# A fixed first expert in a mixture-of-experts stage: its weights issued ahead of the routing, and the other experts in a new order of sizes

## The chip, the cores and the metric

The kernel runs on one core of one Trainium2 chip. The metric is the device time of one execution in microseconds (us). The kernel before takes 1392.49 us, the median of three runs (1391.41 to 1393.52).

## What is computed

A two-layer decoder trunk on 264 rows of 1024 values (256 rows of a new sequence and 8 single rows that continue older ones), all in 32-bit floats. The first layer is a state-space and gating mixer with a dense feed-forward part, the second a convolution module, and last a mixture of experts, which is where the change lies:

```python
def moe_swiglu(h, router, wg, wu, wd):
    logits = (h @ router).astype(jnp.float32)
    top_v, top_i = lax.top_k(logits, TOP_K)              # 2 of 8 experts for each row
    gates = jax.nn.softmax(top_v, axis=-1)
    out = jnp.zeros_like(h)
    for e in range(N_EXPERTS):
        gate_e = jnp.sum(jnp.where(top_i == e, gates, 0.0), axis=-1)[..., None].astype(h.dtype)
        out = out + gate_e * swiglu(h, wg[e], wu[e], wd[e])
    return out
```

Each expert has three matrices of 1024 x 2816, 34.6 MB together. With the reference's inputs the eight experts get 43, 50, 83, 76, 50, 60, 58 and 108 rows.

## The kernel before

**Items.** The mixture runs as eight items, one expert each. Each item has room for a fixed number of rows, its slots: `SEQ_CAP` (line 29) gives 128, 64, 96, 64, 96, 96, 64, 64 in this order, and `SEQ_RANK` (line 28) says which expert goes where, by its place among the experts sorted by their number of rows: the fullest first, then the fifth, the second, the sixth and so on. Rows that find no slot would be worked off in extra rounds of eight items; with these inputs there are none. Seven items are written out, the eighth is a loop that runs once.

**Pieces and the ring.** The weights of an expert come in 24 pieces (`piece_table`, line 45): four blocks of the inner dimension, the first of 2 units and three of 3 units, each with four gate and up pieces and two down pieces. A unit is 512 KB, so a piece has 1 or 1.5 MB and an expert 66 units. SBUF has a ring of 33 units: 13 pieces, half an expert. Pieces 13 to 23 of an expert lie where its pieces 0 to 12 lay. SyncE (SP) issues all pieces in the order in which TensorE uses them (`expert`, line 556); ahead of each it waits until the pieces that lay there are used up (`free`, line 562), which TensorE counts in the semaphore `w_used`. Piece 8 of an expert, for example, needs the pieces up to 20 of the expert before. In items of 64 and 128 slots TensorE counts each piece, in items of 96 slots (which go through the weights as 64 and 32 rows) each pair.

**The order of work of an item** (`moe_item`, line 2151, `up` 2165, `up_mid` 2183, `down` 2225): up block 0, up block 1, down block 0, up 2, up 3, down 1, 2 and 3. Between these stand short steps: the gates' table is turned (2108, for items after one of 96 slots 2119 too), the activations are turned (2221, 2218), the result of the item before is scattered to the sum in three blocks (2136 after 96 slots, 2144 after 128, 2147 after 64), and the rows of the next item, which GpSimd fetches by an indirect DMA (733), are turned in (2099).

**Routing.** After the last row of the router, VectorE ranks the logits, TensorE counts each row's place in its expert (the tile `pos`, lines 2061 to 2068), VectorE sorts the experts (1504 to 1512), writes their order for SP (1513, `ord_ready`), makes the table of slots (1517 to 1520) and the selection of the first item's rows (`select`, 1523 to 1529). TensorE then turns the input rows (2070) and gathers the first item's rows with this selection (`gather`, 2074), and ScalarE (1001) and VectorE (1572) copy the halves to SBUF. VectorE does its copy only after the gates' arithmetic (1531 to 1567). SP waits for `ord_ready` (605), reads the number of the first expert and only then issues its pieces.

Of the kernel before, what the change touches and what calls it, by code (L numbers as in the profile page):

```python
# [7 lines left out]
ALU = mybir.AluOpType  # L8
# [3 lines left out]
P = 128  # L12
# [5 lines left out]
BLK = 3  # L18
# [8 lines left out]
EXP = 8  # L27
SEQ_RANK = (0, 4, 1, 5, 2, 3, 6, 7)
SEQ_CAP = (128, 64, 96, 64, 96, 96, 64, 64)
REPS = {64: 1, 96: 2, 128: 2}  # L30
STATIC = 7
# [13 lines left out]
def piece_table():  # L45

    units = [0] * PIECES
    for k, (b0, b1) in enumerate(DBLK):
        for n in list(range(UP_ORDER[k], UP_ORDER[k] + 4)) + [DOWN_ORDER[k], DOWN_ORDER[k] + 1]:
            units[n] = b1 - b0  # L50
    at, starts = 0, []
    for n in range(PIECES):
        starts.append(at % RING_UNITS)
        at += units[n]
    assert starts[RING_PIECES] == 0 and at == 2 * RING_UNITS
    before = [range(RING_PIECES, PIECES) if n < RING_PIECES else range(RING_PIECES) for n in range(PIECES)]
    last = [max(m for m in before[n] if starts[m] < starts[n] + units[n] and starts[n] < starts[m] + units[m])
            for n in range(PIECES)]
    slots = list(range(RING_PIECES))
    for n in range(RING_PIECES, PIECES):  # L60
        slots.append(min(m for m in range(RING_PIECES) if last[m] >= n and m not in slots[RING_PIECES:]))
        assert slots[n] <= last[n]
    return units, starts, last, slots


UNITS, STARTS, LAST_OVER, PIECE_SLOT = piece_table()
GATE_DONE = (3, 7, 13, 17)
UP_DONE = (4, 8, 14, 18)
# [147 lines left out]
def build(nc, i, o):  # L216
# [5 lines left out]
    with ctx:  # L222
# [5 lines left out]
        def sem(name):  # L228

            if name not in sems:  # L230
                sems[name] = ctx.enter_context(nc.semaphore(name))
            return sems[name]
# [29 lines left out]
        def reg(at, n):  # L262
            return region[:, at:at + n]
# [113 lines left out]
        cmp1 = rt[:, 192:384]  # L377
        cmp2 = rt[:, 384:576]
        ltm = reg(20544, 64)
        valid = reg(20608, 3)  # L380
# [34 lines left out]
        def filled(eng, name):  # L415

            eng.wait_ge(sem("psum_full"), NUM[name] + 1)
# [24 lines left out]
        for n in range(3):  # L442
            arrived[f"w_small{n}"] += 64
        PIECE_SEMS = [(name, arrived[name]) for name in sorted(arrived)]
        PIECE_SEMS += [(f"mw{s}", 0) for s in range(len(PIECE_SEMS), RING_PIECES)]

        def piece_cols(at):

            n = 1024 * UNITS[at]
            if STARTS[at] >= BIG_UNITS:  # L450
                return region[:, 0:n]
            return big[:, 1024 * STARTS[at]:1024 * STARTS[at] + n]
# [18 lines left out]
        def _(sp):  # L471
# [83 lines left out]

            def expert(e, seq, begun=True):

                g = i["moe_w_gate"][0, bass.ds(e, 1)].rearrange("a (c p) n -> p (a c) n", p=P)
                u = i["moe_w_up"][0, bass.ds(e, 1)].rearrange("a (c p) n -> p (a c) n", p=P)
                d = i["moe_w_down"][0, bass.ds(e, 1)].rearrange("a (b p) n -> p (a b) n", p=P)  # L560

                def free(at):

                    if at >= RING_PIECES:
                        sp.wait_ge(sem("w_used"), seq * PIECES + (LAST_OVER[at] + 1))
                    elif begun:
                        sp.wait_ge(sem("w_used"), seq * PIECES + (LAST_OVER[at] + 1 - PIECES))
                    elif at == 11:
                        filled(sp, ("xt2", 5))
                    elif at == RING_PIECES - 1:  # L570
                        sp.wait_ge(sem("t_full4"), 1)
                        sp.wait_ge(sem("t_full5"), 1)
                        sp.wait_ge(sem("hrows_stored"), 48)

                def load_up(n, k):

                    for j in range(2):
                        for m, w in ((0, g), (1, u)):
                            at = n + 2 * j + m
                            free(at)  # L580
                            dst = piece_cols(at).rearrange("p (c n) -> p c n", c=4)
                            first = 256 * DBLK[k][0]
                            sp.dma_start(dst, w[:, 4 * j:4 * j + 4, first:first + 2 * WIDE[k]]).then_inc(
                                sem(PIECE_SEMS[PIECE_SLOT[at]][0]), 32)

                def load_down(n, k):

                    b0, b1 = DBLK[k]
                    for r in range(2):
                        free(n + r)  # L590
                        dst = piece_cols(n + r).rearrange("p (b n) -> p b n", b=b1 - b0)
                        first = 2 * b0 + r * (b1 - b0)
                        sp.dma_start(dst, d[:, first:first + b1 - b0, :]).then_inc(  # L593
                            sem(PIECE_SEMS[PIECE_SLOT[n + r]][0]), 32)

                load_up(0, 0)
                load_up(4, 1)
                load_down(8, 0)
                load_up(10, 2)
                load_up(14, 3)  # L600
                load_down(18, 1)
                load_down(20, 2)
                load_down(22, 3)

            sp.wait_ge(sem("ord_ready"), 1)

            def chosen(s):
                return sp.value_load(tint[0:1, s], min_val=0, max_val=EXP - 1)

            expert(chosen(slice(2, 3)), 0, False)  # L610
            with sp.Fori(1, EXP) as s:
# [143 lines left out]
        def _(act):  # L755
# [237 lines left out]
            for k in range(BLK):  # L993
                act.dma_start(hrows[P * k:P * k + ROWS[k], :], htok[0:ROWS[k], k, :]).then_inc(sem("hrows_stored"), 16)
            act.wait_ge(sem("gate_diff"), 1)
            a.activation(gt12[:, 0:3], v12[:, 0:3], ACT.Exp).then_inc(sem("gate_exp"), 1)

            def moe_xg(cap, n4):
# [67 lines left out]

            moe_xg(SEQ_CAP[0], 0)
            for s in range(STATIC):
                moe_item(s, 0)
# [23 lines left out]
        def _(dve):  # L1093
# [3 lines left out]
            def then(ins):  # L1097

                order[0] += 1
                ins.then_inc(sem("dve_step"), 1)  # L1100
                dve.wait_ge(sem("dve_step"), order[0])
# [365 lines left out]
            for c in range(DC):  # L1467
# [35 lines left out]
            ej = lambda ap: ap.rearrange("p (e j) -> p e j", e=EXP)  # L1503
            then(v.scalar_tensor_tensor(out=key, in0=tile("pos")[:, 24:32], scalar=8.0, in1=eidx, op0=ALU.mult,
                                        op1=ALU.subtract))
            v.scalar_tensor_tensor(out=posm, in0=tile("pos")[:, 0:24], scalar=1000.0, in1=mask, op0=ALU.add,
                                   op1=ALU.mult).then_inc(sem("pos_ready"), 1)
            then(v.tensor_tensor(ej(pt1[:, 0:64]), k8a(key), k8b(key), ALU.is_gt))
            then(v.tensor_reduce(rank8, ej(pt1[:, 0:64]), AX.X, ALU.add))
# [5 lines left out]
            pe4 = bc(ej(perm), 1, [P, BLK, EXP, EXP])  # L1515
            dve.wait_ge(sem("pos_ready"), 1)
            then(v.tensor_tensor(pk, pe4, bc(k8(posm), 2, [P, BLK, EXP, EXP]), ALU.mult))
# [4 lines left out]

            def select(cap, at):

                for b in range(BLK):
                    ins = v.tensor_scalar(Sel[:, b, 0:cap], iota[:, 0:cap], ptab[:, b, at], None, ALU.is_equal)
                ins.then_inc(sem("sel_ready"), 1)

            select(SEQ_CAP[0], slice(0, 1))
            v.tensor_copy(cnt, tile("pos")[:, 24:32]).then_inc(sem("pos_ready"), 1)  # L1530
            then(v.tensor_tensor(tmp24, L, m1, ALU.mult))
# [5 lines left out]
            then(v.memset(gtab.rearrange("p k n -> p (k n)"), 0.0))  # L1537
            dve.wait_ge(sem("pos_ready"), 2)
            then(v.tensor_tensor(ej(pt1[:, 0:64]), ej(perm), k8a(cnt), ALU.mult))
# [27 lines left out]
            reach()  # L1567

            def moe_xg(cap, n5):

                dve.wait_ge(sem("t_full5"), n5 + 1)
                v.tensor_copy(xg[:, 4:8, 0:cap], psum[5][:, 0:4 * cap].rearrange("p (c j) -> p c j", c=4)).then_inc(
                    sem("t_free5"), 1)

# [27 lines left out]
            def moe_item(s, t):  # L1602
# [42 lines left out]
                ins.then_inc(sem("selg_ready"), 1)  # L1645
                select(SEQ_CAP[min(s + 2, EXP - 1)], slice(s + 2, s + 3) if s < STATIC else bass.ds(t + EXP + 1, 1))
                multiply(1)
# [11 lines left out]

            dve.wait_ge(sem("acc_ready"), 6)  # L1660
            moe_xg(SEQ_CAP[0], 0)
            dve.wait_ge(sem("t_full4"), 1)
            select(SEQ_CAP[1], slice(1, 2))
            for s in range(STATIC):
# [678 lines left out]
```

## Time and profile before

| what | value |
|---|---|
| runs, median of 3 | 1392.49 us |
| profiled execution | 1397.93 us, its span 1396.2 us |
| TensorE busy | 1335.8 us, 96% of the span |
| VectorE, ScalarE, GpSimd busy | 371.4, 177.9, 61.4 us |
| read from HBM | 372.41 MB |
| granted TensorE clock, mean | 0.986 |

Times in the profile are counted from the start of the span. Line numbers are those of the kernel before. The mixture's first matmul starts at 672.32 us.

### The profile page before, as it was taken

What the parts mean: (1) busy time and instruction counts of PE and PEld (TensorE: products, weight loads), DVE (VectorE), ACT (ScalarE), POOL (GpSimd) and SP (SyncE); (2) the same over time, 40 slices, a digit from 0 to 9 for tenths busy, and PEclk for the clock granted to TensorE, in tenths of its full rate; (3) what the DMA queues carried; (4) which work ended last, traced back from release to release, by engine and by line L of the source; (5) the groups of instructions that cost most, each with busy time, mean ns of one, the idle gap of its engine ahead of it and who ended that gap; (6) DMA issues with size and microseconds to landing.
All of it is one profiled execution on the core that took longest, in us unless ns stands there. A gap on an engine that the chain in (4) does not pass through costs nothing.

```text
span 1396.2 us, 18086 instructions
## 1 busy us (share of the span) xinstructions
PE 1335.8 (96%) x7651; PEld 850.7 (61%) x7651; DVE 371.4 (27%) x825; ACT 177.9 (13%) x376; POOL 61.4 (4%) x87
## 2 busy tenths in 40 slices
PE   6999998999999999989999999999999999999976
PEld 5888887888888888758755434334343343344432
DVE  3535885421111017933200011101111011010102
ACT  1231424010001001042100000010000100000002
POOL 2003210000000102000000000000000000000000
PEclk9999999999999999999999999999999999999998
DMA  8536722564546333410999999999999999999993
GB/s 263 205 123 234 265 91 91 181 202 127 177 148 212 98 121 121 128 43 16 358 402 402 402 398 399 393 402 394 405 391 402 403 392 404 387 393 403 391 404 157
DMA packets 169666, 381.48 MB, mean 273 GB/s; under 512 B 7660, under 2 KB 63516, under 8 KB 169530
## 3 DMA queue, kind: packets, MB, share of 16 engines
q1 hardware_dynamic: 161571, 358.96, 69.3%
q0 software_dynamic: 3184, 11.40, 2.7%
q10 hardware_dynamic: 4834, 9.99, 2.2%
q8 instruction: 61, 1.00, 0.3%
q14 instruction: 16, 0.13, 0.0%
HBM read 372.41 MB, written 9.01 MB: 273 GB/s over the span
## 4 chain that ended last, share of the span: by engine, by line
PE 88%; DMA 6%; SPq 2%; DVE 2%; ACT 1%; issue 1%; ACTq 0%; DVEq 0%
PE ps L1711 34%; PE ps L2179 15%; PE ps L2244 11%; PE ps L2194 8%; PE ps L2204 4%; DMA big<-in_moe_w_up_dram 3%; PE ps L1937 3%; PE ps L2255 2%; DMA region<-in_moe_w_down_dram 1%; PE ps L2000 1%; SPq L593 1%; PE ps L2136 1%; PE ps L2147 1%; PE ps L2221 1%; DMA big<-in_w_in_even_dram 1%
## 5 line engine op out<-in xcount | busy, mean ns | idle before, releaser
L1711 PE MATMUL ps<-big 128*128 128x264 f32 x1376 | 314.6, 391 | 4.1 <-DMA big<-in_w_in_even_dram 4.1
L1711 PEld LDWEIGHTS ps<-big 128*128 128x128 f32 x1376 | 264.3, 193 | 50.6 <-DMA big<-in_w_in_even_dram 4.2
L2179 PE MATMUL ps<-big,region 128*64 128x384 f32 (+3 forms) x1200 | 219.6, 462 | 10.8 <-DMA big<-in_moe_w_up_dram 7.0
L2179 PEld LDWEIGHTS ps<-big,region 128*64 128x64 f32 (+1 forms) x1200 | 114.3, 148 | 111.6 <-issue 65.3
L1711 PE MATMUL ps<-region,big 128*128 128x264 f32 x704 | 160.0, 390 | 3.7 <-ACT region L965 3.7
L2244 PE MATMUL ps<-big,region 128*64 128x512 f32 (+1 forms) x608 | 154.6, 598 | 2.6 <-DMA big<-in_moe_w_down_dram 2.1
L1711 PEld LDWEIGHTS ps<-region,big 128*128 128x128 f32 x704 | 134.5, 192 | 27.2 <-issue 4.1
L2194 PE MATMUL ps<-big,region 128*64 128x384 f32 (+1 forms) x720 | 111.7, 461 | 2.8 <-DMA big<-in_moe_w_gate_dram 1.5
L2244 PEld LDWEIGHTS ps<-big,region 128*64 128x64 f32 (+1 forms) x608 | 49.8, 143 | 93.1 <-issue 89.0
L2194 PEld LDWEIGHTS ps<-big,region 128*64 128x64 f32 x720 | 51.4, 137 | 60.0 <-issue 47.9
L1626 DVE TENSOR_TENSOR region<-region,ps 128x384 f32<-128x384 f32 (+1 forms) x24 | 12.2, 520 | 231.7 <-PE ps L2179 231.7
L1025 ACT ACTIVATE region<-ps 128x384 f32<-128x384 f32 (+1 forms) x36 | 16.2, 463 | 378.0 <-PE ps L2179 229.3
L2204 PE MATMUL ps<-big,region 128*32 128x384 f32 (+1 forms) x720 | 61.7, 461 | 0.0
L1615 DVE TENSOR_TENSOR region<-region,ps 128x384 f32<-128x384 f32 (+1 forms) x12 | 6.3, 522 | 140.2 <-PE ps L2194 140.2
L2204 PEld LDWEIGHTS ps<-big,region 128*32 128x32 f32 x720 | 22.2, 109 | 31.7 <-issue 28.6
L1415 DVE SCALAR_TENSOR_TENSOR region<-region,par 128x256 f32<-128x256 f32 x90 | 38.8, 482 | 1.0
L1937 PE MATMUL ps<-region,big 128*128 128x264 f32 x160 | 35.8, 386 | 0.0
L733 POOL DMA_INDIRECT region<-hrows,rowidx x8 | 7.4, 923 | 644.9 <-DVE rowidx L1580 356.4
L1937 PEld LDWEIGHTS ps<-region,big 128*128 128x128 f32 x160 | 30.4, 190 | 5.2
L1358 DVE TENSOR_TENSOR big<-big,ps 128x264 f32<-128x264 f32 x16 | 6.9, 429 | 99.9 <-PE ps L1711 70.0
L767 ACT ACTIVATE region<-big 128x264 f32<-128x264 f32 x32 | 12.8, 419 | 148.2 <-DVE big L1358 114.6
L2255 PE MATMUL ps<-big,region 128*32 128x512 f32 x228 | 30.8, 597 | 0.0
(373 smaller groups left out, 1017.3 us busy)
## 6 DMA issues: line engine op xcount, KB each, us to landing
big<-in_moe_w_up_dram SPq DMA_DIRECT2D x48, 1536.0 KB
big<-in_moe_w_gate_dram SPq DMA_DIRECT2D x40, 1536.0 KB
big<-in_moe_w_down_dram SPq DMA_DIRECT2D x40, 1536.0 KB
big<-in_w_in_even_dram SPq DMA_DIRECT2D x10, 2048.0 KB
big<-in_moe_w_gate_dram SPq DMA_DIRECT2D x16, 1024.0 KB
big<-in_moe_w_up_dram SPq DMA_DIRECT2D x16, 1024.0 KB
big<-in_moe_w_down_dram SPq DMA_DIRECT2D x16, 1024.0 KB
region<-in_moe_w_gate_dram SPq DMA_DIRECT2D x8, 1536.0 KB
```

The costliest lines, as they stand in the source:

```text
L593: sp.dma_start(dst, d[:, first:first + b1 - b0, :]).then_inc(sem(PIECE_SEMS[PIECE_SLOT[n + r]][0]), 32)
L1025: ins = a.activation(sgm[n % 2][:, 0:WIDE[k]], psum[r if reps == 2 else k % 2][:, 0:WIDE[k]], ACT.Silu)
L1415: ins = v.scalar_tensor_tensor(out=dst, in0=ca[:, c, k:k + TP], scalar=col("conf_dw_w", 8 * k + c), in1=dst, op0=ALU.mult, op1=ALU.add)
L1711: ins = mm(ps[:, 0:T], w[:, c, cols:cols + P], src[:, c, :], start=c == 0, stop=c == nk - 1)
L1937: ins = mm(ps[:, 0:T], w[:, c, P * (n % 2):P * (n % 2) + P], mix[:, c, :], start=c == DC, stop=c == DC - 1)
L2000: ins = mm(ps[CB * j:CB * (j + 1), 0:TP], tapw[:, n, gr, j, :], rep[n][:, j, 4 * gr:4 * gr + TP], start=gr == 0, stop=gr == TG - 1)
L2136: ins = mm(psum[4 + h][:, :], turned[rows, P * b:P * b + P], ysb[rows, at:at + 512], start=m == 0, stop=m == 1)
L2179: ins = mm(out, xg[:, 4 * j + c, 0:cap], w[:, c, r, :], start=j + c == 0, stop=j + c == 4)
L2194: ins = mm(psum[m][64 * r:64 * r + 64, 0:WIDE[k]], xg[:, 4 * j + c, 0:64], w[:, c, r, :], start=j + c == 0, stop=j + c == 4)
L2204: ins = mm(psum[2 + k % 2][at:at + 32, 0:WIDE[k]], xg[:, 4 * j + c, 64:96], ws[m][:, c, r, :], start=j + c == 0, stop=j + c == 4)
L2244: ins = mm(out, lhsT, w[:, b - b0, 512 * h:512 * (h + 1)], start=b + r == 0, stop=b + r == 11)
L2255: ins = mm(psum[7][at:at + 32, :], hT32[:, b, r, :], ws[r][:, b - b0, 512 * h:512 * (h + 1)], start=b == 0, stop=b == 10)
```

## The change

Expert 0 is always the first item, and that item has 96 slots. Its sort key is set to a value above all others. The other seven are sorted as before, by their number of rows, and run in the order of sizes 64, 64, 128, 96, 96, 64, 64. SP issues the first 13 pieces of expert 0 straight after the convolution's loads, each as soon as what lay at its place has been used, in an order of their own (`EARLY`), and its other pieces by `w_used`. It waits for `ord_ready` only then. VectorE selects expert 0's rows from its own column of the places, ahead of the sort, and copies its half of the gathered rows ahead of the gates' arithmetic; ScalarE does the gates' exponential after its own copy. The order of the pieces, the ring and the work of an item stay.

```diff
-SEQ_RANK = (0, 4, 1, 5, 2, 3, 6, 7)
-SEQ_CAP = (128, 64, 96, 64, 96, 96, 64, 64)
+FIRST_EXPERT = 0
+SEQ_RANK = (0, 4, 5, 1, 2, 3, 6, 7)
+SEQ_CAP = (96, 64, 64, 128, 96, 96, 64, 64)
...
+EARLY = (0, 1, 10, 8, 2, 7, 9, 3, 4, 5, 6, 11, 12)
+EARLY_WAIT = {0: ("cg", 7), 8: ("cg", 5), 2: ("taps", 3), 7: ("taps", 5), 9: ("taps", 6), 3: ("w2", 3), 5: ("w2", 7),
+              11: ("xt2", 5)}
...
+            def first_expert():
+
+                of = weights_of(slice(FIRST_EXPERT, FIRST_EXPERT + 1))
+                for at in EARLY:
+                    if at in EARLY_WAIT:
+                        filled(sp, EARLY_WAIT[at])
+                    if at == RING_PIECES - 1:
                         sp.wait_ge(sem("t_full4"), 1)
                         sp.wait_ge(sem("t_full5"), 1)
                         sp.wait_ge(sem("hrows_stored"), 48)
...
+                    load_piece(of, at)
+                for at in range(RING_PIECES, PIECES):
+                    sp.wait_ge(sem("w_used"), LAST_OVER[at] + 1)
+                    load_piece(of, at)
...
+            first_expert()
             sp.wait_ge(sem("ord_ready"), 1)
...
-            act.wait_ge(sem("gate_diff"), 1)
-            a.activation(gt12[:, 0:3], v12[:, 0:3], ACT.Exp).then_inc(sem("gate_exp"), 1)
...
             moe_xg(SEQ_CAP[0], 0)
+            act.wait_ge(sem("gate_diff"), 1)
+            a.activation(gt12[:, 0:3], v12[:, 0:3], ACT.Exp).then_inc(sem("gate_exp"), 1)
...
+            dve.wait_ge(sem("pos_ready"), 1)
+            v.tensor_copy(cnt, tile("pos")[:, 24:32]).then_inc(sem("pos_ready"), 1)
+            then(v.tensor_scalar(pos0, k8(posm)[:, :, FIRST_EXPERT], -1000.0, None, ALU.add))
...
+            select(SEQ_CAP[0], lambda b: pos0[:, b:b + 1])
+            dve.wait_ge(sem("pos_ready"), 2)
+            then(v.scalar_tensor_tensor(out=key, in0=cnt, scalar=8.0, in1=eidx, op0=ALU.mult, op1=ALU.subtract))
+            then(v.memset(key[:, FIRST_EXPERT:FIRST_EXPERT + 1], 1e6))
...
+            dve.wait_ge(sem("acc_ready"), 6)
+            moe_xg(SEQ_CAP[0], 0)
             then(v.tensor_tensor(tmp24, L, m1, ALU.mult))
...
+            dve.wait_ge(sem("crw_stored"), 32)
             dve.wait_ge(sem("t_full4"), 1)
-            select(SEQ_CAP[1], slice(1, 2))
+            select(SEQ_CAP[1], slot_of(slice(1, 2)))
```

`load_piece` issues one piece by its number, with the destination, the source and the semaphore as before; `weights_of` gives the views of an expert's three matrices.

## Rows read from the trace of the kernel before

**Rows 1.** The page, 40 equal slices of 34.9 us: DMA busy in tenths, GB/s.

```profile
DMA  8536722564546333410999999999999999999993
GB/s 263 205 123 234 265 91 91 181 202 127 177 148 212 98 121 121 128 43 16 358 402 402 402 398 399 393 402 394 405 391 402 403 392 404 387 393 403 391 404 157
```

**Rows 2.** Windows, one per item: length, busy of PE, PEld, DVE, ACT, POOL, clock, DMA, GB/s.

```profile
672.30:791.00 118.70, 117.79 (x382) 68.42 (x382) 5.69 (x16) 7.06 (x18) 1.04 (x1) 1.00 1.03 400
791.00:859.40 68.40, 67.09 (x387) 28.46 (x388) 9.39 (x20) 4.79 (x10) 0.95 (x1) 1.00 1.03 397
859.40:956.80 97.40, 96.56 (x743) 38.97 (x739) 11.93 (x27) 7.34 (x18) 0.91 (x1) 1.00 1.03 399
956.80:1025.90 69.10, 67.65 (x405) 29.23 (x403) 9.57 (x21) 4.79 (x10) 0.91 (x1) 1.00 1.03 399
1025.90:1127.00 101.10, 97.46 (x741) 38.23 (x737) 12.01 (x27) 7.45 (x18) 0.90 (x1) 1.00 1.03 399
1127.00:1227.70 100.70, 99.69 (x758) 39.38 (x754) 12.34 (x28) 7.35 (x18) 0.90 (x1) 1.00 1.02 394
1227.70:1297.00 69.30, 68.02 (x408) 29.31 (x406) 9.61 (x22) 4.91 (x11) 0.89 (x1) 1.00 1.03 398
1297.00:1382.00 85.00, 70.76 (x397) 30.33 (x393) 10.46 (x23) 6.53 (x13) 0.90 (x1) 0.98 0.91 353
```

**Rows 3.** Timeline of PE: matmuls that waited for a piece to land (item 5, item 8).

```profile
1040.94 2.80 PE L2194 MATMUL ps<-big,region 128*64 128x384 f32 x16 [0.27 <-DMA big<-in_moe_w_up_dram]
...
1315.32 4.24 PE L2179 MATMUL ps<-big,region 128*64 128x384 f32 x16 [2.55 <-DMA big<-in_moe_w_up_dram]
...
1376.13 2.79 PE L2244 MATMUL ps<-region 128*64 128x512 f32 x12 [0.91 <-DMA region<-in_moe_w_down_dram]
```

**Rows 4.** Timelines of SP, ACT, DVE and PE ahead of the first item.

```profile
664.12 0.50 SPq L583 DMA_DIRECT2D big<-in_moe_w_gate_dram  x1
...
661.84 2.49 ACT L990 ACTIVATE region<-ps 128x512 f32<-128x512 f32 x5 [0.25 <-PE ps L2042]
...
670.53 0.60 ACT L1001 ACTIVATE region<-ps 128x512 f32<-128x512 f32 x1 [3.30 <-PE ps L2084]
...
661.55 0.18 DVE L1506 SCALAR_TENSOR_TENSOR region<-ps,region 128x24 f32<-128x24 f32 x1
...
664.07 0.68 DVE L1526 TENSOR_SCALAR region<-iota,region 128x128 f32<-128x128 f32 x3
...
664.90 5.59 PE L2084 MATMUL ps<-region 128*128 128x128 f32 x48 [0.91 <-ACT region L990]
...
672.32 8.01 PE L2179 MATMUL ps<-big,region 128*128 128x256 f32 x36 [1.82 <-DMA big<-in_moe_w_gate_dram]
```

**Rows 5.** Window between the convolution's loads and the routing, columns as in rows 2.

```profile
600.00:650.00 50.00, 45.56 (x308) 36.10 (x301) 17.33 (x41) 16.42 (x33) 0.00 (x0) 0.97 0.02 4
```

**Rows 6.** Timeline of PE: one scatter block after 64, after 128 and after 96 slots.

```profile
1320.40 1.21 PE L2147 MATMUL ps<-region 64*128 64x512 f32 x4 [0.47 <-ACT region L1041]
...
814.18 1.98 PE L2144 MATMUL ps<-region 128*128 128x512 f32 x4
...
976.75 1.99 PE L2136 MATMUL ps<-region 64*128 64x512 f32 x8 [0.71 <-ACT region L1041]
```

**Rows 7.** Chain of waits and SP's timeline at the end of item 6 (96 slots), two windows.

```profile
1219.78 5.30 PE ps L2244 x24
1225.08 2.71 PE ps L2255 x24
...
1219.84 0.98 SPq L593 DMA_DIRECT2D big<-in_moe_w_down_dram  x2
...
1218.00:1222.00 4.00, 4.00 (x32) 1.14 (x24) 0.00 (x0) 0.00 (x0) 0.00 (x0) 1.00 0.81 299
1044.00:1048.00 4.00, 2.54 (x34) 0.86 (x28) 0.00 (x0) 0.00 (x0) 0.00 (x0) 1.00 1.03 344
```

**Rows 8.** The page, DMA issues: a small transfer, with its time from issue to landing.

```profile
spread<-region ACTq DMA_DIRECT2D x5, 143.5 KB, 2.4
```

More of the change, by code:

```diff
@@ L66 @@
 UNITS, STARTS, LAST_OVER, PIECE_SLOT = piece_table()
+PIECE_OF = {}
+for _k in range(4):
+    for _j in range(4):
+        PIECE_OF[UP_ORDER[_k] + _j] = (("gate", "up")[_j % 2], _k, _j // 2)
+    for _r in range(2):
+        PIECE_OF[DOWN_ORDER[_k] + _r] = ("down", _k, _r)
+EARLY = (0, 1, 10, 8, 2, 7, 9, 3, 4, 5, 6, 11, 12)
+EARLY_WAIT = {0: ("cg", 7), 8: ("cg", 5), 2: ("taps", 3), 7: ("taps", 5), 9: ("taps", 6), 3: ("w2", 3), 5: ("w2", 7),
+              11: ("xt2", 5)}
+SLOT_SEMS = ("w_slot0", "w_slot3", "mw2", "w_slot1", "w_small0", "w_slot2", "w_small1", "mw7", "mw8", "mw9", "mw10",
+             "w_small2", "mw12")
 GATE_DONE = (3, 7, 13, 17)
@@ L378, in build @@
         cmp2 = rt[:, 384:576]
+        pos0 = rt[:, 1328:1331]
         ltm = reg(20544, 64)
@@ L443, in build @@
             arrived[f"w_small{n}"] += 64
-        PIECE_SEMS = [(name, arrived[name]) for name in sorted(arrived)]
-        PIECE_SEMS += [(f"mw{s}", 0) for s in range(len(PIECE_SEMS), RING_PIECES)]
+        PIECE_SEMS = [(name, arrived.get(name, 0)) for name in SLOT_SEMS]
         def piece_cols(at):
@@ L554, in _, with weights_of, load_piece @@
                         sem(REP_SEMS[n][0]), 16)
[L556 to L570, printed above, removed]
+            def weights_of(e):
+                return {"gate": i["moe_w_gate"][0, e].rearrange("a (c p) n -> p (a c) n", p=P),
+                        "up": i["moe_w_up"][0, e].rearrange("a (c p) n -> p (a c) n", p=P),
+                        "down": i["moe_w_down"][0, e].rearrange("a (b p) n -> p (a b) n", p=P)}
+            def load_piece(of, at):
+                what, k, part = PIECE_OF[at]
+                b0, b1 = DBLK[k]
+                if what == "down":
+                    dst = piece_cols(at).rearrange("p (b n) -> p b n", b=b1 - b0)
+                    first = 2 * b0 + part * (b1 - b0)
+                    src = of[what][:, first:first + b1 - b0, :]
+                else:
+                    dst = piece_cols(at).rearrange("p (c n) -> p c n", c=4)
+                    src = of[what][:, 4 * part:4 * part + 4, 256 * b0:256 * b0 + 2 * WIDE[k]]
+                sp.dma_start(dst, src).then_inc(sem(PIECE_SEMS[PIECE_SLOT[at]][0]), 32)
+            def first_expert():
[4 more added lines that the diff above has]
+                    if at == RING_PIECES - 1:
                         sp.wait_ge(sem("t_full4"), 1)
@@ L573, in free, with expert @@
                         sp.wait_ge(sem("hrows_stored"), 48)
[L575 to L603, printed above, removed]
+                    load_piece(of, at)
+                for at in range(RING_PIECES, PIECES):
+                    sp.wait_ge(sem("w_used"), LAST_OVER[at] + 1)
+                    load_piece(of, at)
+            def expert(e, seq):
+                of = weights_of(bass.ds(e, 1))
+                for at in range(PIECES):
+                    if at >= RING_PIECES:
+                        sp.wait_ge(sem("w_used"), seq * PIECES + (LAST_OVER[at] + 1))
+                    else:
+                        sp.wait_ge(sem("w_used"), seq * PIECES + (LAST_OVER[at] + 1 - PIECES))
+                    load_piece(of, at)
+            first_expert()
             sp.wait_ge(sem("ord_ready"), 1)
@@ L608, in chosen @@
                 return sp.value_load(tint[0:1, s], min_val=0, max_val=EXP - 1)
-            expert(chosen(slice(2, 3)), 0, False)
             with sp.Fori(1, EXP) as s:
@@ L1503, in _, with select @@
             ej = lambda ap: ap.rearrange("p (e j) -> p e j", e=EXP)
-            then(v.scalar_tensor_tensor(out=key, in0=tile("pos")[:, 24:32], scalar=8.0, in1=eidx, op0=ALU.mult,
-                                        op1=ALU.subtract))
             v.scalar_tensor_tensor(out=posm, in0=tile("pos")[:, 0:24], scalar=1000.0, in1=mask, op0=ALU.add,
                                    op1=ALU.mult).then_inc(sem("pos_ready"), 1)
+            dve.wait_ge(sem("pos_ready"), 1)
+            v.tensor_copy(cnt, tile("pos")[:, 24:32]).then_inc(sem("pos_ready"), 1)
+            then(v.tensor_scalar(pos0, k8(posm)[:, :, FIRST_EXPERT], -1000.0, None, ALU.add))
+            def select(cap, at):
+                for b in range(BLK):
+                    ins = v.tensor_scalar(Sel[:, b, 0:cap], iota[:, 0:cap], at(b), None, ALU.is_equal)
+                ins.then_inc(sem("sel_ready"), 1)
+            select(SEQ_CAP[0], lambda b: pos0[:, b:b + 1])
+            dve.wait_ge(sem("pos_ready"), 2)
+            then(v.scalar_tensor_tensor(out=key, in0=cnt, scalar=8.0, in1=eidx, op0=ALU.mult, op1=ALU.subtract))
+            then(v.memset(key[:, FIRST_EXPERT:FIRST_EXPERT + 1], 1e6))
             then(v.tensor_tensor(ej(pt1[:, 0:64]), k8a(key), k8b(key), ALU.is_gt))
@@ L1515, in _ @@
             pe4 = bc(ej(perm), 1, [P, BLK, EXP, EXP])
-            dve.wait_ge(sem("pos_ready"), 1)
             then(v.tensor_tensor(pk, pe4, bc(k8(posm), 2, [P, BLK, EXP, EXP]), ALU.mult))
@@ L1521, in _, with moe_xg @@
             dve.wait_ge(sem("rtok_ready"), 2)
[L1523 to L1530, printed above, removed]
+            def moe_xg(cap, n5):
+                dve.wait_ge(sem("t_full5"), n5 + 1)
+                v.tensor_copy(xg[:, 4:8, 0:cap], psum[5][:, 0:4 * cap].rearrange("p (c j) -> p c j", c=4)).then_inc(
+                    sem("t_free5"), 1)
+            dve.wait_ge(sem("acc_ready"), 6)
+            moe_xg(SEQ_CAP[0], 0)
             then(v.tensor_tensor(tmp24, L, m1, ALU.mult))
@@ L1537, in _ @@
             then(v.memset(gtab.rearrange("p k n -> p (k n)"), 0.0))
-            dve.wait_ge(sem("pos_ready"), 2)
             then(v.tensor_tensor(ej(pt1[:, 0:64]), ej(perm), k8a(cnt), ALU.mult))
@@ L1567, in _ @@
             reach()
[L1569 to L1573, printed above, removed]
             def rows_known(s, t):
@@ L1645, in moe_item @@
                 ins.then_inc(sem("selg_ready"), 1)
-                select(SEQ_CAP[min(s + 2, EXP - 1)], slice(s + 2, s + 3) if s < STATIC else bass.ds(t + EXP + 1, 1))
+                select(SEQ_CAP[min(s + 2, EXP - 1)], slot_of(slice(s + 2, s + 3) if s < STATIC else bass.ds(t + EXP + 1, 1)))
                 multiply(1)
@@ L1658, in moe_item, with slot_of @@
                 ins.then_inc(sem("ysb_hi"), 1)
-            dve.wait_ge(sem("acc_ready"), 6)
-            moe_xg(SEQ_CAP[0], 0)
+            def slot_of(at):
+                return lambda b: ptab[:, b, at]
+            dve.wait_ge(sem("crw_stored"), 32)
             dve.wait_ge(sem("t_full4"), 1)
-            select(SEQ_CAP[1], slice(1, 2))
+            select(SEQ_CAP[1], slot_of(slice(1, 2)))
             for s in range(STATIC):
```

## The prediction

> **What bounds the kernel now.** I read the 40 slices first. DMA is nearly idle in slices 17 and 18 (43 and 16 GB/s), while the kernel routes, and then full to the end at about 400 GB/s [rows 1]. That last stretch is the mixture. Cut into its eight items, DMA is busy throughout, at 394 to 400 GB/s up to 1297 us, and TensorE is busy for nearly as long [rows 2]. So two limits lie close together, and the question is which one ends last and where.
>
> The pace of the weights comes from matmuls that waited for a piece [rows 3]. From 1040.94 (piece 5 of item 5) to 1315.32 (piece 7 of item 8), 52 + 132 + 20 = 204 units land: 1.345 us each. From there to 1376.13, 46 units: 1.322 us each. From the first piece (672.3 [rows 4]) to the last, 526 units in 703.8 us: 1.338 us. An expert of 66 units so takes 88.3 us to load. An item takes TensorE 118.7 us with 128 slots, 97 to 101 with 96 and 68 to 69 with 64 [rows 2]: items of 64 are faster than their weights, the others slower, and the ring (33 units, 44 us of loading) evens that out.
>
> TensorE's own time depends on the item before, whose result it scatters in three blocks: 1.21 us each after 64 slots, 1.98 after 128, 1.99 after 96 [rows 6]. Read from rows 2: 128 first 118.7; 64 after 128 68.4; 96 after 64 97.4; 64 after 96 69.1; 96 after 96 100.7. Worked out: 64 after 64 is 68.4 less 3 x 0.77, 66.1. The order of before sums to 118.7 + 68.4 + 97.4 + 69.1 + 97.4 + 100.7 + 69.1 + 66.1 = 686.9 us. It really takes from 672.3 to 1376.13 + 2.79 = 1378.9, 706.6 us. The other 19.7 us are waits for pieces: 3.7 in item 5 and about 15.8 in item 8. **The mixture is thus bound by loading**: it begins when the router has chosen, runs without a pause, and ends with the last piece.
>
> **The change, part by part.**
>
> *The early pieces.* 33 units, 44 us of loading, move from behind the routing to a stretch in which DMA moves 4 GB/s [rows 5]. TensorE's work beside it keeps its place. Pieces 11 and 12 still come late (around 664 and 670 us) but are used only after seven other steps of the item; their waits on SP hold back nothing that is due sooner. Cost: nothing, covered by the idle DMA; without that cover each would cost its 4 us.
>
> *The start of the first item.* Before, the selection ended at 664.75, the gather ran from 664.90 for 5.59 us, ScalarE copied until 671.13, and the first matmul came at 672.32, after its piece had landed [rows 4]. Now the selection follows the places (661.73) after a copy, an addition and three selections of about 0.65 us together: about 662.8. The gather then waits for ScalarE's fifth copy, which ends at 664.33. So it starts about 664.4. Its 48 matmuls have 96 instead of 128 columns: between 4.2 us (by columns) and 5.59 (no change); I take 5.5, because the weights that they load are the same size. With 0.5 for the smaller copy TensorE starts at **670.4** (669.0 to 671.3): 1.9 us gained.
>
> *The moved waits.* VectorE's copy stands ahead of the gates' arithmetic, and the exponential behind ScalarE's copy, so the gates are ready perhaps 4 us later, about 675. They and the next selection are first needed after block 0 of the first item, some 11 us after its start, 681; ScalarE's and VectorE's next work on the item is due then too. Hidden by 6 us; a longer delay would pass one to one into TensorE. SP needs the order only for expert two, some 90 us later; the sort, now behind the selection, is off the path, and GpSimd's row fetches stand where they stood. The added wait for stores issued around 622 us is long fulfilled.
>
> *The order of sizes.* The multiset of sizes is the same. TensorE's own time: 96 first 93.8 (97.4 less three blocks); 64 after 96 69.1; 64 after 64 66.1; 128 after 64 122.3; 96 after 128 99.7; 96 after 96 100.7; 69.1; 66.1. Sum 686.9, as before: no gain, no loss. Without waits the mixture would end at 670.4 + 686.9 = 1357.3, 21.6 us sooner. But now the ring counts. Before, slow and fast items mostly alternated and DMA never stopped. Now the 128 and two 96 stand together: they take 322.7 us for weights that load in 265, so the ring is full and **DMA has to stop**; in item 1 the early pieces have filled it. Lost loading time isn't recovered, and two fast items follow each slow stretch. Their waits:
>
> The last release that finds DMA idle is that of piece 8 of the first 64, at the end of down block 2 of the 96 before, 8.0 us before that item ends (1219.8 to 1227.8, with SP's issue at 1219.84 [rows 7]). From there 46 + 66 = 112 units must land: 112 x 1.338 = 149.9 us, and 2.0 us between release and flow and landing (a 143.5 KB transfer lands in 2.4 us, of which some 0.4 is its bytes [rows 8]): 151.9. TensorE without waits reaches the last piece after 8.0 + 69.1 + 66.1 - 2.8 = 140.4. Each pair of 64s thus waits **11.5 us**. Bounds: at 1.322 us a unit 9.7; and 15.8, what the same sequence (96, 64, 64) waited at the end of the kernel before, where the ring was not quite full. I take 11.5, as DMA there had just begun to run dry (0.81 busy at 1218 to 1222 [rows 7]), and after the longer slow stretch it will have done so fully.
>
> *Sum.* 670.4 + 686.9 + 2 x 11.5 = 1380.3, against 1378.9: **1.4 us later**. The tail is the same. The profiled execution took 1397.93 us, 1.7 beyond its span and 5.4 above the median of the runs; put on the median: 1392.5 + 1.4 = **1393.9 us**, no change that can be measured (0.2% is 2.8 us, about what a measurement of this kernel can tell). The gain of the early pieces, 44 us of loading, is given back as idle DMA.
>
> **A rule weighed.** The rows show 1.338 us a unit, 392 GB/s, and no window above 411. The Trainium skill (DMA: Bandwidth & Descriptors, Anatomy of one DMA) gives a transfer 2.0 us plus its bytes at 436 GB/s, so by it the 58.7 MB of a pair would land in an estimated 137 us, ahead of TensorE, and the sum would be 1357.3. The trace differs, with 392 measured; the pace of the rows stands.
>
> **The rivals.**
>
> 1. *The ring never runs far dry: faster.* It needs a pair's 112 units in 138.4 us (140.4 less 2.0), 1.236 us each, or DMA to keep flowing through the slow stretch. Without waits the end is 21.6 us sooner, 1371 us; with 5 us a pair, 11.6 sooner, 1381. For it: a part of the 1.338 is disturbance, as the row fetches press the rate to 344 GB/s for 4 us [rows 7]. Against: even the undisturbed tail ran at 1.322. The skill's rule above would do just this. Chance 0.12.
>
> 2. *The lag of the slowest queue outlasts the slow stretch: slower.* If some DMA engine stays behind the others even while the ring is full, each pair waits as item 8 did, 15.8 us: 670.4 + 686.9 + 31.6 = 1388.9, 10 us later, 1402.5. It decides from the point where the last 96 ends. For it: item 8 waited that long although DMA had partly run dry shortly before. Against: the slow stretch is now some 57 us longer than its loading. Chance 0.09.
>
> 3. *The change doesn't do what it says.* If expert 0 had more than 96 rows or another count more than its slots, extra rounds would add hundreds of us; with 43 rows, and 108, 83, 76, 60 and fewer in 128, 96, 96 and 64 slots, they can't. If the early pieces landed late, the start would stay at 672.3 or later and only the new order's waits remain: 1396 us. Chance 0.04.
>
> **How the numbers follow.** The forecast has chance 0.75. Its own range: waits of 9.7 to 14 a pair and a start of 669.0 to 671.3 give 1375.3 to 1386.2, from 1389 to 1400 on the median. Of it I put 0.44 within 0.2%, 0.29 above (the bounds reach further up than down) and 0.02 below. With the rivals: faster 0.02 + 0.12 = 0.14, same 0.44, slower 0.29 + 0.09 + 0.04 = 0.42. The range 1389 to 1400 leaves out most of rivals 1 and 2, 0.2.
>
> **What would show it.** In the changed kernel: DMA busy between 600 and 660 us; the first matmul of the mixture near 670.4; no wait for a piece in items 1 and 2; DMA share well under 1 in the 128 and the 96s; waits for pieces of 10 to 12 us in item 3 and as many in item 8, and hardly any elsewhere. Waits under 5 us in both, or DMA at full share through items 4 to 6, would make the prediction wrong, as would waits in items that I have at none.

## The result, and the profile after

The changed kernel takes 1397.17 us (median of 20 runs, 1392.78 to 1405.21), the kernel before on the same chip 1393.7 us (20 runs, 1390.6 to 1399.29): a ratio of 1.0026, interval 1.0015 to 1.0037, or 3.6 us slower with 2.1 to 5.2. The time lies in the predicted range. The forecast ratio was 1.0010 (1.4 us), so the loss is just past the 0.2% that I called no change. The profiled execution took 1399.64 us, its span 1397.9, at a mean granted clock of 0.988.

Line numbers below are those of the changed kernel. The page first, 40 slices of 34.9 us, counted from 0, as in [rows 1]:

```profile
DMA  8536822564546333484899999999998998999995
GB/s 267 202 123 229 270 91 91 181 198 131 176 148 211 98 121 120 128 283 173 301 378 371 395 400 403 405 392 403 400 347 305 360 373 308 355 380 405 392 403 203
```

Slices 17 and 18, which moved 43 and 16 GB/s, now move 283 and 173: the early pieces. In exchange slices 29, 30 and 33 fall to 347, 305 and 308, where [rows 1] has 391 to 404. The windows of the eight items, columns as in [rows 2] (length, busy of PE, PEld, DVE, ACT, POOL, clock, DMA, GB/s):

```profile
671.50:765.20 93.70, 92.73 (x726) 38.47 (x726) 10.31 (x41) 9.16 (x20) 0.95 (x1) 1.00 0.94 352
765.20:834.20 69.00, 67.72 (x405) 29.16 (x403) 9.48 (x21) 4.69 (x10) 0.90 (x1) 1.00 1.03 397
834.20:911.90 77.70, 66.84 (x385) 27.77 (x381) 9.36 (x20) 4.89 (x10) 1.00 (x1) 1.00 1.03 403
911.90:1034.50 122.60, 121.91 (x397) 70.16 (x399) 10.85 (x24) 7.63 (x18) 0.93 (x1) 1.00 1.03 397
1034.50:1134.40 99.90, 99.03 (x741) 38.95 (x741) 12.27 (x27) 7.45 (x18) 0.90 (x1) 1.00 0.88 328
1134.40:1235.10 100.70, 99.69 (x760) 39.43 (x757) 12.33 (x28) 7.34 (x18) 0.90 (x1) 1.00 0.93 346
1235.10:1304.10 69.00, 67.72 (x404) 29.15 (x403) 9.38 (x21) 4.69 (x10) 0.89 (x1) 1.00 1.03 397
1304.10:1382.00 77.90, 68.75 (x392) 30.54 (x388) 8.91 (x20) 4.68 (x10) 0.96 (x1) 0.98 0.97 379
```

Compare each window's length with its PE busy time. In six items they lie about 1 us apart. In items 3 and 8 they lie 10.9 and 9.2 apart: the second 64 of each pair waits. From the first matmul of item 3 (834.00) to that of item 4 (911.89) it takes 77.9 us, against 66.1 of TensorE's own work: a wait of 11.8. Item 8, from 1303.89 to the end of its last down matmuls at 1382.44, takes 78.5: a wait of 12.4. The DMA share tells where the loading time went. It is 1.03 where DMA runs without a pause, and 0.94, 0.88 and 0.93 in items 1, 5 and 6. Worked out as (1.03 less the share) / 1.03 x the length, that is 8.2 + 14.5 + 9.8 = 32.5 us of idle loading. Worked out from the bytes instead (352, 328 and 346 GB/s against about 400), it is 43 us. About 3 us of it, at the start of item 1, are piece 12, which was issued at 674.74 only; the rest is SP waiting for room in the ring. The early pieces that had landed before the mixture (27 of the 33 units, all but pieces 11 and 12) are worth 27 x 1.338 = 36 us. **The 36 us gained ahead were lost again, nearly all of them to a full ring.**

TensorE's waits for pieces from 655 to 1400 us in the changed kernel, the largest three (us in total, times, longest):

```profile
PE ps L2191 <- DMA big<-in_moe_w_up_dram: 7.3, 7, 1.3
PE ps L2256 <- DMA big<-in_moe_w_down_dram: 4.3, 5, 1.1
PE ps L2191 <- DMA big<-in_moe_w_gate_dram: 3.5, 4, 1.0
```

All of them lie in items 3 and 8, none above 1.3 us. Here such a list shows late loading as many small waits, one per piece, and not as one gap. Nor does it hold all of the loss: these three rows and two smaller ones sum to 17.6 us of the 24.2, in part because a group of matmuls that begins after a wait is recorded as longer too (2.80 us for 16 of item 3, against 10.54 for 64 in item 2, 2.64 for 16). Only the item's length shows the whole.

The start of the mixture, from the timelines of VectorE, TensorE and ScalarE:

```profile
662.44 0.63 DVE L1519 TENSOR_SCALAR region<-iota,region 128x96 f32<-128x96 f32 x3
...
665.02 5.57 PE L2096 MATMUL ps<-region 128*128 128x96 f32 x48 [0.45 <-issue]
...
670.63 0.49 ACT L1005 ACTIVATE region<-ps 128x384 f32<-128x384 f32 x1 [5.23 <-PE ps L2096]
...
671.48 3.68 PE L2206 MATMUL ps<-big,region 128*64 128x256 f32 x32 [0.88 <-ACT region L1005]
...
675.64 0.58 DVE L1519 TENSOR_SCALAR region<-iota,region 128x64 f32<-128x64 f32 x3
```

The first matmul now waits for ScalarE's copy and no longer for a piece [rows 4]. Start 671.48 instead of 672.32, end of the last down matmuls 1382.44 instead of 1378.86: the mixture ends 3.6 us later, about as the medians differ. The span grew by only 1.7 us because the tail behind the mixture ran faster in this execution: see the last section.

### The profile page after: what moved, and what is told of

Same layout as the page of the kernel before. It is cut to its first block, busy times and chain, and to the rows that moved or that the text cites. A ratio compares the mean times of both kernels' runs of the same rounds, so it can differ in the third digit from the quotient of the medians.

```text
span 1397.9 us, 18046 instructions
## 1 busy us (share of the span) xinstructions
PE 1340.2 (96%) x7651; PEld 856.7 (61%) x7651; DVE 371.2 (27%) x827; ACT 178.0 (13%) x376; POOL 62.3 (4%) x87
## 4 chain that ended last, share of the span: by engine, by line
PE 84%; DMA 6%; DVE 5%; SPq 2%; issue 1%; ACT 1%; ACTq 0%; DVEq 0%
PE ps L1723 30%; PE ps L2191 13%; PE ps L2256 11%; PE ps L2206 8%; PE ps L2216 4%; DMA region<-in_moe_w_gate_dram 3%; DVE region L1421 3%; PE ps L1949 3%; PE ps L2267 2%; SPq L585 2%; DMA region<-in_moe_w_down_dram 1%; DMA big<-in_moe_w_down_dram 1%; PE ps L1732 1%; PE ps L2148 1%; PE ps L2233 1%
```

## The experiments

**Theory.** The mixture is bound by loading wherever fast items follow each other. The ring holds 33 units of lead and no more; whatever DMA could have loaded while the ring is full is lost. So early pieces pay only as far as the next slow stretch doesn't fill the ring anyway, and each pair of 64s behind a slow stretch costs TensorE about 11.5 us. **Rivals:** the early pieces are worth nothing, or their full loading time; the loss has nothing to do with the order; a lag of the slowest DMA queue makes the waits, not the ring.

Four kernels ran on one chip, with the kernel before at 1395.72 us (13 runs, 1392.55 to 1398.22); the fifth ran later, with the kernel before at 1393.0 us (3 runs, 1391.86 to 1395.67). All diffs are against the changed kernel.

**1. The early pieces with the old order.** The first expert is number 7, which these inputs make the fullest; all items are as before.

```diff
-FIRST_EXPERT = 0
-SEQ_RANK = (0, 4, 5, 1, 2, 3, 6, 7)
-SEQ_CAP = (96, 64, 64, 128, 96, 96, 64, 64)
+FIRST_EXPERT = 7
+SEQ_RANK = (0, 4, 1, 5, 2, 3, 6, 7)
+SEQ_CAP = (128, 64, 96, 64, 96, 96, 64, 64)
```

> The early pieces with the order of sizes of before (expert 7, which has the most rows, is fixed as the first, with 128 slots, so that the eight items are those of the kernel before one by one). Theory A, the ring: the ring is full at the start, DMA has to stop during the 128 (118.7 us for weights that load in 88.3), then runs through; waits of about 14 us are left, all in item 8, and the time is 4 to 8 us below the kernel before. Rival B, the early pieces are worth nothing at all and the loss of the change comes from its other parts: no change to 4 us above. Rival C, they count in full: 20 us below.

Measured: 1389.56 us (8 runs), ratio 0.9959 (0.9946 to 0.9973), 5.7 us faster. Windows of items 1 and 8, columns as above:

```profile
671.30:790.00 118.70, 117.81 (x382) 68.35 (x383) 9.09 (x38) 9.33 (x20) 1.03 (x1) 1.00 0.84 301
1292.50:1374.60 82.10, 71.03 (x394) 29.61 (x390) 8.97 (x20) 4.68 (x10) 0.90 (x1) 0.96 0.95 369
```

The DMA share of 0.84 in item 1 is 21.9 us of idle loading, and 29 by its bytes (301 GB/s against 400); in [rows 2] it was 1.03. Of the 36 us loaded ahead some 7 are then left, about what the time gained. The wait in item 5 falls from 3.7 to 0.8 us. That in item 8 stays at 16.0 (82.1 less 66.1; it was 15.8 before), 2 more than I expected. DMA moves 398 and 397 GB/s in items 5 and 6: here the two 96s don't make it stop. The two rivals on the worth of the early pieces fall: it is neither 0 nor 36 us.

**2. The new order without the early pieces.** SP waits for the order before it issues anything for expert 0, and issues in plain order.

```diff
-EARLY = (0, 1, 10, 8, 2, 7, 9, 3, 4, 5, 6, 11, 12)
+EARLY = tuple(range(13))
...
-            first_expert()
             sp.wait_ge(sem("ord_ready"), 1)
+            first_expert()
```

> The order of sizes of the change without the early pieces: SP waits for the order before it issues the first expert's pieces, in the order of their use. Theory A, the ring: with nothing loaded ahead the two 64s behind the first item wait about 12 and 22 us, and item 8 again 11.5; 26 to 34 us above the kernel before. Rival B, the early pieces are worth nothing: as the changed kernel, 2 to 5 us above.

Measured: 1422.99 us (4 runs), ratio 1.0206 (1.0186 to 1.0226), 28.8 us slower. Windows of items 1, 2, 3 and 8:

```profile
668.20:766.60 98.40, 94.98 (x724) 38.57 (x724) 10.02 (x39) 7.91 (x18) 0.95 (x1) 0.98 1.03 398
766.60:846.00 79.40, 70.94 (x403) 29.82 (x400) 9.47 (x21) 4.69 (x10) 0.90 (x1) 0.98 1.03 399
846.00:933.40 87.40, 68.48 (x385) 28.21 (x385) 9.36 (x20) 4.89 (x10) 1.00 (x1) 1.00 1.03 402
1325.40:1404.00 78.60, 69.43 (x394) 30.69 (x390) 8.91 (x20) 4.68 (x10) 0.96 (x1) 0.98 0.97 376
```

With no lead at the start, items 1, 2 and 3 wait 4.7, 10.3 and 21.3 us (lengths less 93.7, 69.1 and 66.1), while item 8 waits 12.5 as in the changed kernel. The 4.7 us in item 1 I had not expected. **So the order costs about 29 us and the early pieces give 25 of them back.** Under the old order the same pieces, with the earlier start, give 6.

**3. Slow and fast items in turn.** The same pieces, sizes and first expert; only the order differs.

```diff
-SEQ_RANK = (0, 4, 5, 1, 2, 3, 6, 7)
-SEQ_CAP = (96, 64, 64, 128, 96, 96, 64, 64)
+SEQ_RANK = (0, 4, 2, 5, 3, 1, 6, 7)
+SEQ_CAP = (96, 64, 96, 64, 96, 128, 64, 64)
```

> The changed kernel with its other seven experts in the order 64, 96, 64, 96, 128, 64, 64. Theory A, the ring: the slow items are too short to stop DMA for long, so only item 8 waits, about 7 us; 12 to 16 us below the kernel before. Rival B, a lag of the slowest queue that no full ring takes away: item 8 waits some 15 us as in the kernel before; 5 to 7 us below. Rival C, the order isn't what costs the time: 2 to 5 us above, as the changed kernel.

Measured: 1384.17 us (6 runs), ratio 0.9925 (0.9902 to 0.9948), 10.5 us faster than before. Windows of items 5, 7 and 8:

```profile
999.10:1099.50 100.40, 97.85 (x740) 38.83 (x739) 12.14 (x27) 7.56 (x18) 0.97 (x1) 1.00 1.03 401
1225.00:1293.00 68.00, 66.83 (x385) 30.62 (x386) 9.23 (x20) 4.70 (x10) 0.94 (x1) 1.00 1.02 389
1293.00:1367.20 74.20, 68.78 (x395) 31.40 (x391) 8.92 (x20) 4.69 (x10) 0.97 (x1) 0.98 0.97 376
```

The wait at the end is 8.0 us. Item 5 waits 3.0 us (100.4 less 97.4) and item 4 about 0.9, which I had not expected; so it is a little slower than the 12 to 16 below that stood there. The place is the one where the kernel before waited 3.7 us [rows 3], behind 64, 96, 64: my hand calculation took the ring's lead at the end of an item and not piece by piece. That the order of the same work is worth 14 us against the changed kernel (0.9925 against 1.0026 of the kernel before) shows that the order alone is worth more than the whole loss.

**4. In turn up to the end.** As before, but the seventh item is a 96. It leaves out the extra rounds: the looped last item has 64 slots where the seventh has 96, so rows beyond the slots could not be worked off; these inputs have none.

```diff
-SEQ_RANK = (0, 4, 5, 1, 2, 3, 6, 7)
-SEQ_CAP = (96, 64, 64, 128, 96, 96, 64, 64)
+SEQ_RANK = (0, 4, 2, 5, 1, 6, 3, 7)
+SEQ_CAP = (96, 64, 96, 64, 128, 64, 96, 64)
```

> The changed kernel with its other seven experts in the order 64, 96, 64, 128, 64, 96, 64 (in this form right only while no extra rounds are needed, as with these inputs). Theory A, the ring: no two 64s stand together, no item waits for a piece, and the mixture is bound by TensorE; 18 to 23 us below the kernel before. Rival B, the lag of the slowest queue: waits of 5 us or more in items 6 and 8; 10 to 15 us below. Rival C, the order isn't what costs the time: 2 to 5 us above.

Measured: 1376.31 us (4 runs), ratio 0.9857 (0.9838 to 0.9876), 20.0 us faster. TensorE's largest waits from 660 to 1375 us, then windows of items 1, 5 and 8 with the sum over all eight:

```profile
PE ps L2233 <- DVE region L1543: 3.0, 4, 0.9
PE ps L2148 <- ACT region L1045: 1.9, 3, 0.7
PE ps L2233 <- ACT region L1005: 1.3, 4, 0.3
```

```profile
675.60:769.30 93.70, 92.68 (x724) 38.44 (x724) 10.41 (x41) 9.24 (x20) 0.95 (x1) 1.00 0.94 353
...
1005.30:1127.90 122.60, 121.94 (x397) 69.69 (x395) 10.69 (x24) 7.53 (x18) 1.07 (x1) 1.00 1.02 393
...
1293.70:1364.00 70.30, 69.14 (x412) 30.24 (x409) 9.38 (x22) 4.71 (x11) 0.92 (x1) 1.00 0.88 342
sum 688.40, PE 679.59 PEld 303.33 DVE 82.86 ACT 50.69 POOL 7.65; mean PE 84.95 PEld 37.92 DVE 10.36 ACT 6.34 POOL 0.96
```

No wait for a piece is left. The mixture takes 688.2 us (675.65 to 1363.87), 1.3 above TensorE's own 686.9: **the bound has passed from the loading to TensorE.** The rival of the slowest queue expected waits of 5 us or more in items 6 and 8; there are none. The Trainium skill (Perfetto Trace Analysis, Optimization Strategy) says that where the most-contended engine changes over time, interleaving the regimes may help; runs 3 and 4 agree with it.

**5. All four 64s at the end.** Does the cost of a fast item depend on how many stand behind each other?

```diff
-SEQ_RANK = (0, 4, 5, 1, 2, 3, 6, 7)
-SEQ_CAP = (96, 64, 64, 128, 96, 96, 64, 64)
+SEQ_RANK = (0, 1, 2, 3, 4, 5, 6, 7)
+SEQ_CAP = (96, 128, 96, 96, 64, 64, 64, 64)
```

> All four 64-slot experts stand at the end, one behind the other: 96, 128, 96, 96, 64, 64, 64, 64. Ring theory (the ring gives a fast item at most its 33 units of lead; the first 64 behind another runs out by about 11.5 us, each further one gets its pieces at the pace of the DMA engines and so waits about 22 us): no wait in items 1 to 5, waits of about 11, 22 and 22 us in items 6, 7 and 8, a mixture of about 687 + 55 = 742 us, and a time 32 to 38 us above the kernel before. Theory that a pair of 64s costs the same wherever it stands (only the number of pairs counts, 11.7 us each): two pairs here, as in the changed kernel, and a time 1 to 5 us above the kernel before. Theory of the lag of the slowest queue: the lag is caught up behind the first wait, so that the later items wait no longer than the first, 3 waits of about 15.8 us, and a time 14 to 20 us above the kernel before.

Measured: 1430.65 us (2 runs), ratio 1.0267 (1.0216 to 1.0317), 37.2 us slower. Windows of items 2 and 5 to 8, and the sum over all eight:

```profile
765.70:891.20 125.50, 124.54 (x416) 71.36 (x412) 11.29 (x25) 7.63 (x18) 1.17 (x1) 1.00 0.84 299
...
1091.80:1160.60 68.80, 67.52 (x403) 29.06 (x401) 9.38 (x21) 4.69 (x10) 0.89 (x1) 1.00 1.03 397
1160.60:1238.90 78.30, 66.90 (x386) 28.90 (x383) 8.97 (x20) 4.68 (x10) 0.94 (x1) 1.00 1.03 399
1238.90:1327.40 88.50, 69.61 (x386) 28.25 (x385) 8.97 (x20) 4.68 (x10) 0.93 (x1) 0.98 1.03 399
1327.40:1414.90 87.50, 70.79 (x395) 29.24 (x393) 8.91 (x20) 4.68 (x10) 0.96 (x1) 0.98 0.97 375
sum 743.70, PE 691.58 PEld 303.05 DVE 82.90 ACT 50.50 POOL 7.71; mean PE 86.45 PEld 37.88 DVE 10.36 ACT 6.31 POOL 0.96
```

The waits are 0, 12.2, 22.4 and 21.4 us (lengths less 66.1): the first 64 lives on the ring's lead, the second uses it up, and from then on an item takes what its weights take, 88.5 and 87.5 us against 66 x 1.338 = 88.3. This is the clearest reading of the ring. The cost is not per pair, and it doesn't shrink behind the first wait, so both rivals of this run fall.

| kernel | median | ratio to before | piece waits in the mixture |
|---|---|---|---|
| kernel before | see above | 1 | 3.7 + 15.8 |
| changed kernel | 1397.17 us | 1.0026 | 11.8 + 12.4 |
| 1, early pieces, old order | 1389.56 us | 0.9959 | 0.8 + 16.0 |
| 2, new order, no early pieces | 1422.99 us | 1.0206 | 4.7 + 10.3 + 21.3 + 12.5 |
| 3, in turn | 1384.17 us | 0.9925 | 0.9 + 3.0 + 8.0 |
| 4, in turn to the end | 1376.31 us | 0.9857 | 0 |
| 5, four 64s at the end | 1430.65 us | 1.0267 | 12.2 + 22.4 + 21.4 |

Run 3 keeps the extra rounds and beats both kernels; run 4 beats all for inputs like these.

## Why the prediction was right, and where it was off

- **What bounds it** was right: loading, by the ring. TensorE's own sum, 686.9 us in any order, held: in the changed kernel the lengths of the items sum to 710.9 and the waits to 24.2, which leaves 686.7; run 4 shows it almost bare. One sign that the prediction named failed: the DMA share in the 128 is 1.03 and not well under 1. The 128 takes 122.6 us for weights that load in 88.3, so it gives back 34 of the ring's 44 us of lead, and DMA stops in the two 96s behind it only (0.88 and 0.93). The waits came out none the less, because the ring was full again ahead of the second pair.
- **The wait of a pair** was predicted from the release of piece 8 to the last landing, 151.9 us. SP's timeline at the two releases, and TensorE's around the last wait of each pair:

```profile
757.28 1.48 SPq L585 DMA_DIRECT2D big<-in_moe_w_down_dram  x2
...
1227.16 0.99 SPq L585 DMA_DIRECT2D big<-in_moe_w_down_dram  x2
```

```profile
893.75 2.80 PE L2256 MATMUL ps<-big,region 128*64 128x512 f32 x12 [0.95 <-DMA big<-in_moe_w_down_dram]
...
909.08 2.80 PE L2256 MATMUL ps<-region 128*64 128x512 f32 x12 [0.96 <-DMA region<-in_moe_w_down_dram]
...
1364.40 2.80 PE L2256 MATMUL ps<-big,region 128*64 128x512 f32 x12 [0.96 <-DMA big<-in_moe_w_down_dram]
```

  From 757.28 to 909.08 it took 151.8 us: the step is exact, and with it 11.8 for the wait against 11.5. In item 8 the stretch from the release to piece 19 took 137.2 us (1227.16 to 1364.40) against 136.5 in item 3 (757.28 to 893.75), and so its wait is 12.4. What makes these 0.7 us stays open. The Trainium skill (DMA: Bandwidth & Descriptors, Anatomy of one DMA) fits 2.0 us plus the bytes at 436 GB/s to a transfer that GpSimd issues, which would be an estimated 137 us for the pair; these pieces are issued by SP, and the trace, with 151.8, does not agree with it. The prediction left that condition out, and its "no window above 411" is off by little: the kernel before moved 416 GB/s from 1226 to 1230 us.
- **The early pieces cost nothing**: shown. In the same stretch as [rows 5] the changed kernel moves 226 GB/s where it moved 4, and TensorE is busy for 45.56 us in both. From SP's last issue ahead of the early pieces (596.30 before, 596.88 now) to the places (661.33 and 661.91) it takes 65.0 us in both:

```profile
600.00:650.00 50.00, 45.56 (x314) 35.99 (x307) 16.83 (x40) 16.20 (x33) 0.00 (x0) 0.97 0.62 226
```

- **The moved waits stayed hidden**: the selection that follows the gates starts at 675.64, where I had put 675, and no wait in item 1 comes from it. Piece 12 was issued at 674.74 rather than about 670, which no matmul felt.
- **The start of the first item** was the worst of the terms: 671.48 instead of 670.4. The gather started at 665.02, not 664.4, and nearly all of that lies ahead of the change: the places were ready 0.58 us later in this execution (661.91 against 661.33), and SP's last issue ahead of the early pieces was as much later. The rest I left out: from the gather's end (670.59) to the first matmul are 0.89 us, of which I had counted 0.5 for the copy. The gain was 0.8 us by the trace, not 1.9; without the 0.58 it is 1.4.
- **The sum**: the mixture ended at 1382.44 instead of 1380.3. The start is 1.1 us later and the two waits 1.2 us longer than predicted, and TensorE's own time is 0.2 shorter. So the mechanism was right, and the failing step is the sizing of these two terms: with a forecast of +1.4 so near the bound of 2.8, 2.2 us put the result past it. Of the 3.3 us between the forecast 1393.9 and the measured 1397.17, 1.2 are the kernel before, whose median was 1392.49 over three runs and 1393.7 over twenty.
- **The rivals.** A ring that never runs dry, and a slowest queue that makes each pair wait 15.8 us, are both shown wrong by 11.8 and 12.4, and by runs 4 and 5. But a lag there is. The prediction put the 15.8 us of the kernel before down to a ring that was not quite full, and the trace doesn't bear that out: there too SP issued piece 8 at its release (1219.84 [rows 7]), and DMA moved as much behind it, 399 GB/s from 1222 to 1370 against 400 from 1230 to 1376 in the changed kernel. Yet piece 19 of item 8 was there after 141.1 us, not after 137.2. TensorE's timeline of the kernel before at piece 19, then the last 5 us in which DMA loads, first the kernel before, then the changed one:

```profile
1360.90 2.80 PE L2244 MATMUL ps<-big,region 128*64 128x512 f32 x12 [0.95 <-DMA big<-in_moe_w_down_dram]
```

```profile
1370.00:1375.00 5.00, 4.55 (x22) 1.35 (x18) 0.00 (x0) 0.00 (x0) 0.00 (x0) 1.00 0.42 169
```

```profile
1374.00:1379.00 5.00, 5.00 (x26) 1.73 (x24) 0.00 (x0) 0.00 (x0) 0.00 (x0) 1.00 0.75 297
```

  With as much moved per us, but less than half of the DMA engines busy over the last 5 us (0.42), some engines must have been behind the others. Run 1 ends the same way (193 GB/s from 1366 to 1371) and waits 16.0. So the rival's lag was in the kernel before, and it is smaller where DMA had to stop for long; that the stop is what takes it away is likely, but no run here tests it alone.

## What to carry to other kernels

Where a stage loads at one pace and computes at another through a ring, work on the lead: load time saved ahead counts only until the ring is full, and two fast items in a row use up more lead than a ring of half an item holds. So put slow and fast items in turn first, and read each item's length against its load time (here 88.3 us) and its own compute time, since the waits themselves appear only as many pieces of about 1 us.

## What the hardware showed that was not expected

**The spread of the runs follows the granted clock.** Over the 20 runs of the changed kernel the time and the mean granted clock go together (correlation -0.95). The fastest, 1392.78 us, had a mean granted clock of 0.993, the slowest, 1405.21 us, 0.982: 12.4 us for 0.011. In the profile the mixture is at 1.00 (0.98 in item 8), so most of what is missing lies outside it. One part lies ahead: with the same code there, the first matmul of the mixture comes at 669.0 us in run 3 (clock 1.00 from 100 to 160 us), at 671.48 in the changed kernel (0.94) and at 675.65 in run 4 (0.94, and 0.97 from 200 to 300 us). Another is the tail. Two windows from about the end of the mixture, first the kernel before, then the changed one:

```profile
1379.00:1396.20 17.20, 6.96 (x15) 2.19 (x14) 9.30 (x14) 6.38 (x12) 0.00 (x0) 0.62 0.16 63
```

```profile
1380.00:1397.90 17.90, 7.65 (x27) 2.50 (x23) 9.15 (x14) 6.41 (x12) 0.00 (x0) 0.80 0.16 60
```

The second window still holds 2.4 us of the mixture; from 1382.44 on its clock is 0.77. The work of the tail is the same, at a mean granted clock of 0.62 and 0.77, which is a mix of the two levels of 1.2 and 2.4 GHz; from the end of the last down matmuls the tail takes 17.3 us in the one and 15.5 in the other. This is why the spans of two profiles can differ by 1.7 us where the medians differ by 3.6: a change of a few us is read from the stage it touches and from the medians, not from two spans.

**A narrower matmul is not shorter here.** The gather's 48 matmuls took 5.59 us with 128 columns [rows 4] and 5.57 with 96. I had bounded them by 4.2 and 5.59; they lie at the upper end, so what sets their pace is not the columns that they stream. The weight loads beside them are busy for 5.43 us in both kernels.
